# A gated MLP and a gated recurrence on one chip: convolution columns, last block, load order and weight rows

### What is the reference?

```python
# layer A
h = rms_norm(x, norm_w[0]); u, v, g = split(h @ w_in_A, 3)         # 3 x 2048 wide
v = layer_norm(gelu(v)).reshape(chunks of 128 tokens, 8 groups, 256)
s = causal(w_s) @ v + b_s                                          # per chunk and group
x = x + (gelu(u) * s * silu(g)) @ w_out_A
# layer B
h = rms_norm(x, norm_w[1]); xb, g = split(h @ w_in_B, 2)           # 2 x 1536 wide
xc = causal_conv4(xb) + conv_b
r = sigmoid(xc @ gate_a + ba); i = sigmoid(xc @ gate_x + bx)       # 12 heads of 128
a = exp(-8 * r * softplus(-lam))
hseq = scan(a, sqrt(1 - a * a) * i * xc)                           # along the tokens
x = x + (hseq * silu(g)) @ w_out_B
out = rms_norm(x, norm_f_w)
```

### What does the change do?

- The first three columns of a convolution tile are written from PSUM plus `hc` (which now holds the bias as well), before the other taps, in place of an addition behind them.
- In the last block no `halo` and no scan state are copied, and tiles get more buffers (convolution 4, its bf16 copy 4, tanh of i 7, square 5, tanh of g 4).
- Block 2's final norm goes behind the last tiles; the last output product is cut at 5 channel tiles, not 6.
- At the start GpSimd's weight loads wait for the first tile of x, and two small loads wait for the first weights; later loads of x wait for steps of the gate product.
- Slots of tiles, outputs and norms, and the order within a slot, are new.
- Weights in DRAM are rows of 4096, 6144, 1536 and 3072 float32 per partition, one row for each partition of a load, where all were pieces of 512.

```diff
+A_ROWS, IN_ROWS, GATE_ROWS, OUT_ROWS = 1, 1, 1, 1
...
-G_END = x_slot(NB - 1) + 6
+G_END = x_slot(NB - 1) + 8
...
-FSC_AT = by_slot((ob_slot(tb, 7) + 4 + j, (tb, j)) for tb in range(3) for j in range(4))
+FSC_AT = by_slot((ob_slot(tb, 7) + 4 + j if tb < 2 else TAIL + (13, 15, 15, 17)[j], (tb, j))
+                 for tb in range(3) for j in range(4))
...
-    a_pk_d = din("a_pk", [16, 8, 128, 512])
+    a_pk_d = din("a_pk", [16, A_ROWS, 128, 4096 // A_ROWS])
...
-    b_in_d = din("b_in", [4, 12, 128, 512])
+    b_in_d = din("b_in", [4, IN_ROWS, 128, 6144 // IN_ROWS])
...
+    THI2, AT2, AQ2, TG2 = [TH[0]] + far[0:2], at2, GU + far[2:3], [TH[1]] + far[3:4]
...
             load("A", 0, j)
+
+        w.wait_ge(d_vw[0], 16)
         e.dma_start(out=ws_raw[:, :, :], in_=a_w_s_d.rearrange("g t s -> t g s")).then_inc(d_ws, 16)
...
+                    if s < 2:
+
+                        w.wait_ge(s_G, 16 * s + X_AFTER[j])
...
+        w.wait_ge(d_x[FIRST_X], 16)
         for i in range(2):
             load_vw(i)
...
-                if tb >= 2:
-                    w.wait_ge(s_hca, tb - 1)
-                e.activation(out=halo[:, tb % 2, c, 0:3], in_=x_bank(m)[:, 509:512],
-                             func=AF.Copy).then_inc(s_halo, 1)
+                if m < ALONE:
+                    if tb >= 2:
+                        w.wait_ge(s_hca, tb - 1)
+                    e.activation(out=halo[:, tb % 2, c, 0:3], in_=x_bank(m)[:, 509:512],
+                                 func=AF.Copy).then_inc(s_halo, 1)
...
-                w.wait_ge(s_halo, m + 1)
+                if m < ALONE:
+                    w.wait_ge(s_halo, m + 1)
+
+                w.wait_ge(s_hcb, 1)
+                w.wait_ge(s_hca, tb)
+                e.scalar_tensor_tensor(out=xc_buf(m)[:, 0:3], in0=x_bank(m)[:, 0:3],
+                                       scalar=par[:, P_CW + 36 + c:P_CW + 37 + c], in1=hc[:, c, 0:3],
+                                       op0=ALU.mult, op1=ALU.add).then_inc(s_cvh, 1)
+                w.wait_ge(s_cvh, m + 1)
                 for t in (2, 1, 0):
...
-                w.wait_ge(s_cv, m + 1)
-                w.wait_ge(s_hca, tb)
-                w.wait_ge(s_z, 1)
-                e.tensor_tensor(out=XC[m % 2][:, 0:3], in0=XC[m % 2][:, 0:3], in1=hc[:, c, 0:3],
-                                op=ALU.add).then_inc(s_cvh, 1)
...
-                w.wait_ge(s_h, m + 1)
-                e.tensor_copy(out=hstate[:, m % NCB:m % NCB + 1], in_=thi_buf(m)[:, 511:512]).then_inc(s_hs, 1)
+                if m < ALONE:
+                    w.wait_ge(s_h, m + 1)
+                    e.tensor_copy(out=hstate[:, m % NCB:m % NCB + 1],
+                                  in_=thi_buf(m)[:, 511:512]).then_inc(s_hs, 1)
```

More of the change, by code:

```diff
@@ L56, in by_slot @@
     return out
-X_K = ((7, 9, 11, 13, 16, 18, 21, 23, 26, 29, 32, 35),
-       (8, 9, 11, 13, 16, 18, 21, 23, 29, 31, 33, 35),
-       (7, 8, 10, 14, 17, 18, 21, 24, 27, 29, 31, 33))
+X_K = ((10, 12, 14, 16, 18, 20, 22, 24, 27, 29, 31, 33),
+       (7, 9, 10, 13, 16, 18, 21, 24, 27, 29, 31, 33),
+       (9, 10, 12, 13, 16, 18, 21, 24, 27, 29, 31, 33))
 ALONE = 3 * NCB
@@ L86 @@
 EXP_AT = tile_slots(1, pair=3)
-GB_AT = tile_slots(2, pair=3)
-SQ_AT = by_slot((x_slot(m + 2 - m % 3) + 1 if m >= ALONE else x_slot(m | 1) + 3, m) for m in range(NB))
+GB_AT = tile_slots(3, pair=3)
+ROOTS = 3
+SQ_AT = by_slot((x_slot(m + ROOTS - 1 - m % ROOTS) + 1 if m >= ALONE else x_slot(m | 1) + 3, m) for m in range(NB))
 SCAN_AT = tile_slots(4, pair=4)
-Y_AT = tile_slots(5, pair=5)
-G_END = x_slot(NB - 1) + 6
-OB_K = (9, 11, 11, 12, 12, 13, 15, 15)
+Y_AT = tile_slots(5, pair=6)
+G_END = x_slot(NB - 1) + 8
+OB_K = (9, 10, 11, 12, 12, 13, 14, 15)
 def ob_slot(tb, i):
@@ L101 @@
 OB_AT = by_slot((ob_slot(tb, i), (tb, i)) for tb in range(3) for i in range(8))
[L103 to L106, removed]
-FSC_AT = by_slot((ob_slot(tb, 7) + 4 + j, (tb, j)) for tb in range(3) for j in range(4))
+HALF = 5
+PARTS = (HALF, 9, 10, 11, 12)
+PART_AT = by_slot((TAIL + (10, 11, 12, 12, 12, 13, 13, 14)[i], i) for i in range(8))
+FSQ_AT = by_slot((ob_slot(tb, 7) + 2 + j // 2 if tb < 2 else TAIL + (10, 11, 11, 11)[j], (tb, j))
+                 for tb in range(3) for j in range(4))
+FMS_AT = {ob_slot(tb, 7) + 4 if tb < 2 else TAIL + 12: tb for tb in range(3)}
+FSC_AT = by_slot((ob_slot(tb, 7) + 4 + j if tb < 2 else TAIL + (13, 15, 15, 17)[j], (tb, j))
+                 for tb in range(3) for j in range(4))
 def norm_slots(a, b, b_last):
@@ L114, in norm_slots @@
                    + [(SLOTS * (tb - 1) + a[j], ("A", tb, j)) for tb in range(1, 4) for j in range(4)])
[L117 to L121, removed]
+NSQ_AT = norm_slots((26, 29, 29, 29), (0, 1, 1, 1), (-4, -3, 0, 0))
+NSC_AT = norm_slots((31, 31, 32, 32), (3, 4, 6, 7), (-2, -1, 0, 1))
+NT_AT = norm_slots((32, 32, 33, 34), (5, 6, 6, 6), (0, 0, 1, 1))
+NMS_AT = dict([(SLOTS * (tb + 1) + 1, ("B", tb, 0, 4)) for tb in range(3)]
               + [(SLOTS * (tb - 1) + 29, ("A", tb, 0, 4)) for tb in range(1, 4)]
-              + [(SLOTS * 4 - 3, ("B", 3, 0, 2)), (SLOTS * 4, ("B", 3, 2, 2))])
+              + [(SLOTS * 4 - 3, ("B", 3, 0, 2)), (SLOTS * 4 + 0, ("B", 3, 2, 2))])
 class Waits:
@@ L168 @@
 LOAD_AT = by_slot((max(chunk_end_slot(CHUNKS[k]) for k in range(n - 3)), n) for n in range(4, len(CHUNKS)))
-WIN_AT = {36: 0, 44: 1, 50: 2, 53: 3}
+WIN_AT = {34: 0, 44: 1, 51: 2, 54: 3}
+GATES_AT = 32
+FIRST_X = 0
+X_AFTER = (3, 5, 5, 7)
 def psum_units():
@@ L225, in psum_units @@
             transposes_at(g)
+            x_tiles(g)
             gates_at(g)
@@ L231, in psum_units @@
             x_tiles(g)
+            g_tiles(g)
             transposes_at(g)
-            g_tiles(g)
-            gates_at(g)
             outputs_of_B(g)
             outputs_of_A(g)
+            gates_at(g)
         if g == 4 * SLOTS - 1:
@@ L280, in build_program @@
     win_at = R.at
-    winB = [R.take("winB%d" % i, [128, 3, 8, 2, 128], BF16) for i in range(4)]
-    waB = R.take("waB", [128, NCB, 128], BF16)
-    wxB = R.take("wxB", [128, NCB, 128], BF16)
+    winB = [R.take("winB%d" % i, [128, 6144], BF16) for i in range(4)]
+    waB = R.take("waB", [128, BW], BF16)
+    wxB = R.take("wxB", [128, BW], BF16)
+    stg_at = R.at
     stg = [R.take("stg%d" % i, [128, 4096], BF16) for i in range(4)]
+    xa_at = R.at
     xa = R.take("xa", [128, 5, D], F32)
@@ L296, in build_program @@
     biasT = R.take("biasT", [128, NCA, 128], F32)
+    wcT_at = R.at
     wcT = R.take("wcT", [128, 8, 128], BF16)
@@ L337, in build_program @@
     ones_m = U.take("ones_m", [128, 128], F32)
-    vw = [Region(at).take("vw%d" % i, [128, 8, 512], BF16)
+    vw = [Region(at).take("vw%d" % i, [128, 4096], BF16)
           for i, at in enumerate([win_at + 12288 * k for k in (1, 2, 3)] + [yTB_at])]
@@ L345, in build_program @@
     U = Region(vn_at + 3 * 4096)
-    AT2 = [U.take("AT2_%d" % i, [128, 512], F32) for i in range(2)]
+    at2 = [U.take("AT2_%d" % i, [128, 512], F32) for i in range(2)]
+    far = [Region(stg_at + 8192 * i + 6144).take("far%d" % i, [128, 512], F32) for i in range(4)]
+    U = Region(xa_at + 4 * 4096)
+    XC2 = [U.take("XC2_%d" % i, [128, 512], F32) for i in range(2)]
+    U = Region(wcT_at)
+    XCB2 = [U.take("XCB2_%d" % i, [128, 512], BF16) for i in range(2)]
     ps = [nc.alloc_psum_tensor("ps%d" % i, [128, 512], F32) for i in range(8)]
@@ L417, in build_program @@
     s_hca = sem("s_hca")
+    s_hcb = sem("s_hcb")
     s_cvh = sem("s_cvh")
@@ L508, in out_part, with buf, had, xc_buf @@
         return (i // 2, i % 2) if s < 3 else (i % 4, i // 4)
+    def buf(m, few, more):
+        return few[m % len(few)] if m < ALONE else (few + more)[(m - ALONE) % len(few + more)]
+    def had(m, few, more):
+        if m < ALONE + len(few):
+            return m - len(few)
+        return None if m < ALONE + len(few + more) else m - len(few + more)
+    THI2, AT2, AQ2, TG2 = [TH[0]] + far[0:2], at2, GU + far[2:3], [TH[1]] + far[3:4]
+    def xc_buf(m):
+        return buf(m, XC, XC2)
+    def xcb_buf(m):
+        return buf(m, XCB, XCB2)
     def thi_buf(m):
-        return THI[m % 4] if m < ALONE else (THI + [TH[0]])[(m - ALONE) % 5]
-    def thi_had(m):
-        return m - 4 if m < ALONE + 4 else None if m == ALONE + 4 else m - 5
+        return buf(m, THI, THI2)
     def at_buf(m):
-        return AT[m % 4] if m < ALONE else (AT + AT2)[(m - ALONE) % 6]
-    def at_had(m):
-        return m - 4 if m < ALONE + 4 else None if m < ALONE + 6 else m - 6
+        return buf(m, AT, AT2)
     def aq_buf(m):
-        return AQ[m % 2] if m < ALONE else (AQ + GU)[(m - ALONE) % 4]
-    def aq_had(m):
-        return m - 2 if m < ALONE + 2 else None if m < ALONE + 4 else m - 4
+        return buf(m, AQ, AQ2)
     def tg_buf(m):
-        return TG[m % 2] if m < ALONE else (TG + [TH[1]])[(m - ALONE) % 3]
-    def tg_had(m):
-        return m - 2 if m < ALONE + 2 else None if m == ALONE + 2 else m - 3
+        return buf(m, TG, TG2)
     def yB_buf(m):
```

(148 more changed lines are left out.)

33 lines of the change are left out of this document (16 added, 17 removed).

### What did one profiled run look like?

One profiled execution on the slowest core, in us unless ns is written; L12 is line 12 of the kernel. 1 busy time (PEld: TensorE's weight loads), 2 busy tenths in 40 slices (PEclk: granted clock), 3 DMA queues, 4 the chain that ended last, 5 costly groups with the idle time before them and its releaser, 6 DMA issues.

```text
span 914.7 us, 14987 instructions; the slowest of 8 cores (905.9 to 914.7 us)
## 1 busy us (share of the span) xinstructions
PE 792.8 (87%) x4716; PEld 459.7 (50%) x4716; DVE 596.2 (65%) x889; ACT 489.0 (53%) x767; POOL 367.0 (40%) x321
## 2 busy tenths in 40 slices
PE   1998999889899899999789899898887999976692
PEld 1443468434344576565334575465433468742361
DVE  1464552457977765655997864644699785577985
ACT  4232441477468637355568565452673665278752
POOL 4004441115566533024576434032474645015652
PEclk9898999999999999999999999999899999998997
DMA  9999999999747899775899989865959595400102
GB/s 181 162 178 206 145 152 212 169 158 201 110 69 109 124 178 175 165 115 68 121 227 151 137 157 166 171 90 67 166 112 205 83 184 70 71 1 23 70 2 92
DMA packets 103021, 119.79 MB, mean 131 GB/s; under 512 B 2464, under 2 KB 97568, under 8 KB 102944
## 3 DMA queue, kind: packets, MB, share of 16 engines
q0 software_dynamic: 78816, 79.43, 63.6%
q1 hardware_dynamic: 24128, 39.40, 14.4%
HBM read 183.57 MB, written 14.68 MB: 217 GB/s over the span
## 4 chain that ended last, share of the span: by engine, by line
PE 46%; DVE 22%; DMA 12%; issue 10%; ACT 6%; POOL 3%; DVEq 1%; another core or an unknown queue 0%; ACTq 0%; POOLq 0%; SPq 0%
PE ps L853 11%; PE ps L831 9%; PE ps L820 7%; PE ps L896 6%; DVE XC L1366 6%; PE ps L874 5%; PE ps L866 4%; DMA winB<-b_in 4%; DVE THI L1411 4%; DVE GU L1332 3%; DMA vw<-a_pk 2%; DVE TH L1328 2%; DMA x<-xa 2%; PE ps L806 2%; DMA stg<-a_pk 2%
## 5 line engine op out<-in xcount | busy, mean ns | idle before, releaser
L831 PE MATMUL ps<-hTA,stg 128*128 128x512 bf16 x1024 | 239.2, 387 | 25.6 <-DVE TH L1328 8.2
L831 PEld LDWEIGHTS ps<-hTA,stg 128*128 128x128 bf16 x1024 | 98.4, 99 | 147.1 <-issue 42.4
L1366 DVE SCALAR_TENSOR_TENSOR XC<-ps,par_sb,XC 128x511 f32<-128x511 f32 x144 | 107.6, 747 | 51.1 <-ACT halo L1115 40.5
L734 POOL TENSOR_TENSOR vn<-TH,GU 128x512 bf16<-128x512 f32 x64 | 90.2, 1409 | 121.8 <-DVE TH L1339 116.9
L853 PE MATMUL ps<-stg,vn 128*128 128x256 bf16 x1024 | 117.2, 275 | 7.1 <-POOL vn L734 4.3
L853 PEld LDWEIGHTS ps<-stg,vn 128*128 128x128 bf16 x1024 | 100.4, 98 | 24.0 <-issue 8.4
L866 PE MATMUL ps<-hTB,winB 128*128 128x512 bf16 x384 | 93.5, 388 | 11.3 <-DVE XC L1366 5.7
L874 PE MATMUL ps<-hTB,winB 128*128 128x512 bf16 x384 | 93.0, 395 | 1.2 <-DVE TG L1386 1.2
L647 POOL DMA_DIRECT2D stg<-a_pk x56 | 52.0, 931 | 85.8 <-PE ps L853 45.1
L748 POOL TENSOR_TENSOR AQ<-AT 128x512 f32<-128x512 f32 x42 | 46.4, 1122 | 91.3 <-ACT AT L1055 91.3
L1411 DVE TENSOR_TENSOR_SCAN THI<-AT,hstate,THI 128x512 f32<-128x512 f32 x46 | 74.8, 1626 | 4.0 <-POOL THI L717 3.4
(11 more groups left out here) (110 smaller groups left out, 1186.9 us busy)
## 6 DMA issues: line engine op xcount, KB each, us to landing
stg<-a_pk POOLq DMA_DIRECT2D x56, 1024.0 KB, 14.6
xa<-x SPq DMA_DIRECT2D x40, 512.0 KB, 9.3
stg<-b_out POOLq DMA_DIRECT2D x12, 768.0 KB, 10.0
x<-xa SPq DMA_DIRECT2D x12, 512.0 KB, 11.4
winB<-b_in POOLq DMA_DIRECT2D x4, 1536.0 KB, 34.9
out<-xa SPq DMA_DIRECT2D x12, 512.0 KB, 4.6
vw<-a_pk POOLq DMA_DIRECT2D x4, 1024.0 KB, 27.9
rt<-x SPq DMA_DIRECT2D x4, 512.0 KB, 9.6
```

The costliest lines, as they stand in the source:

```text
L734: e.tensor_tensor(out=vn[:, :, cc * 128:(cc + 1) * 128], in0=TH[cc % 2][:, :].rearrange("p (j t) -> p j t", j=4), in1=GU[cc % 2][:, :].rea ...
L831: ins = e.matmul(b[:, :], lhsT=wt[:, h, dk, n0:n0 + 128], rhs=hTA[:, dk, :], start=(dk == 0), stop=(dk == 7))
L1366: ins = e.scalar_tensor_tensor(out=XC[m % 2][:, sh:512], in0=x_bank(m)[:, 0:512 - sh], scalar=par[:, P_CW + t * 12 + c:P_CW + t * 12 + c + 1],
```

### How long did it take before?

| what | value |
|---|---|
| time, median of 3 runs | 913.93 us (910.26 to 915.71) |
| profiled execution: its time, its span | 916.25 us, 914.7 us |
| TensorE / VectorE / ScalarE / GpSimd busy | 792.8 / 596.2 / 489.0 / 367.0 us |
| TensorE busy in 0 to 50 us, 780 to 850 us, 850 to 915 us | 28.83, 55.66, 38.87 us |
| granted clock in those stretches | 0.93, 0.93, 0.89 of full |
| DMA packets | 103021, of which 97568 under 2 KB |

### What was predicted before the run?

TensorE was taken as nearly always busy from 50 to 780 us, with idling at the start and last stage. The sum was 913.9 - 4 (start) - 8 (last stage) + 2 (longer packets) = 904 us, range 888 to 923.

### Faster or slower?

The edit cost 2.0% of the run time.

The changed kernel took 931.1 us (median of 4 runs, 930.45 to 932.91) against 913.98 us for the kernel before: ratio 1.0196, 95% interval 1.0161 to 1.0231. It is slower by about 2%; 904 us was forecast, in a range of 888 to 923.

What follows compares the result with a forecast made beforehand.

Steps and rivals of the forecast that it cites:

- I charge 2 us for it: DMA queues: packets of x and of the spills may stand behind longer weight packets; 2 us added to the time.
- the other side: Queues taken in turn: spills some 30 us, not 11.4; 8 us uncovered per block change; 926 us; slower by over 0.5%: 0.23.
- the gains for 12 us: Start and last stage: the gains set against the spills' uncovered waits, forecast at 4 and 8 us.
- The start, forecast at 4 us: Wait of 22.30 us for first V weights: first x tile ahead, small loads behind, first matmuls 4 us sooner.
- the last stage, at 8 us: VectorE's 14.7 us wait for halo copies goes, 7.5 us of block 2's scalings move; with deeper buffers, 8 us gained.
- Little is to be had there: Middle, 50 to 780 us: TensorE is nearly always busy, so little to gain; no size given.
- The weights themselves gain little: Weights' queue: packets 4 to 12 times as long, but most of a packet's 118 ns goes with bytes; little gain.

### Why was the prediction wrong?

- **What decided: whole weight rows beside short pieces on the other DMA queue.** With all of the change but the weights back in pieces of 512, the kernel took 886.8 us, 0.9649 of before, where the whole change is 1.0196 of before: the rows cost 5.5% of 914, some 50 us, and turn a gain of 3.5% into a loss of 2%. Whole rows alone on the old kernel also cost 2% (1.0196), some 18 us; the other 30 us or so come only where the rows meet the rest of the change. In the traces the rows cost 28.8 us up to the end of block 0's work in layer A, where TensorE's wait for `w_s` (the causal weights of layer A) grew from 8.3 to 36.9 us, and 16.1 us in the next block, where a wait of 18.8 us for x came in; after that they gave back 0.7 us.
- **The mechanism.** A weights' packet takes 0.695 us in place of 0.118, and the other queue is served in turn with it, a packet each: while `w_s` was under way, from 26 to 56 us, either queue moved 660 packets. The load of `w_s`, in 64 runs of 512 B on each engine, took 47.7 us and held TensorE for 36.9; laid out in 8 runs of 4 KB, with nothing else touched, it took 13.0 us, and the kernel 904.1 us. With the quarter loads of x (a block's x brought back for the residual) and the spills (the sums between the layers, sent to DRAM) in runs of 4 KB too, all weight rows still whole, it took 890.7 us, and the span was 886.9 us against 884.7 with pieces of 512. The loss is thus undone from the other queue's side alone. The Trainium skill, page "DMA: Bandwidth & Descriptors", section "Queues, rings and completion order", says that an engine goes round the queues that have work, packet by packet. The traces agree on the turns, by the 660 packets of each queue. By the same sentence a packet typically holds 9 to 17 descriptors. Here each run of 512 B counts as a packet (24128 on the queue with 64 runs, 23232 with 8, a difference of 56 on each of 16 engines) and had a turn of its own: in the packet records from 26 to 56 us a `w_s` packet begins within 25 ns of the end of a weights' packet in 99 of 100 cases, where chance would give some 64. So the measurement decides.
- **The step that failed: "I charge 2 us for it".** The prediction saw that packets of x and the spills may stand behind longer ones, even priced it as the other side (a spill's 32 packets at eight times 118 ns, 30 us, total 926 us), and then charged 2 us without saying why 30 us would not come. The measured term is 44 to 50 us. That the other side's 926 us lies near the measured 931.1 is partly luck: it put some 8 us at each of three block changes, where the loss was 28.8 us up to the end of block 0's work in layer A, 16.1 us at the first change and nothing at the others, and it took the gains for 12 us, where they are some 30. Two things were left out. The price was put on the spills alone, whose median landing stayed at 10.5 us; a first victim was `w_s`, with twice a spill's packets, and the second the quarter loads of x, with 29.1 to 54.0 us at the first block against 11.6 to 16.5 with pieces of 512. And the small loads were put behind the first weights as a gain, without asking what they would share the engines with then: seven weight loads already given out, up to 56 long packets on each engine.
- **The start, forecast at 4 us, and the last stage, at 8 us, came out near in size, the first by luck.** With pieces of 512 the first product with V weights began 6.0 us sooner than before (18.6 against 24.6 us), then a wait of 8.3 us for `w_s` that was not there before took some of it back, and block 0 ended 4.3 us sooner. The last stage was 8.6 us shorter. What made up the 8.6 us was not isolated; the 14.7 us wait for the halo copies was mostly replaced by a 12.9 us wait for ScalarE's first tap.
- **"Little is to be had there" for the middle was wrong too.** With pieces of 512 blocks 1 to 3 are 2.1, 3.7 and 11.3 us shorter than before, 17.1 us in all, from the change without its rows. Which part of it brings that (slots, order within a slot, the write of the three columns) was not tried.
- **"The weights themselves gain little" was wrong in the engines' time.** It fell from 63.6% to 52.5% of the span, and the median landing of layer B's input weights from 34.9 to 13.7 us. But TensorE's waits for weights were short already, 15.1 us in all before and 1.2 us in the kernel after, so this could not pay for the rows.
- **The dose did not go evenly.** Weight rows of 2048 elements took 935.4 us, no better than whole rows: `w_s` landed after 35.8 us in place of 47.7, but the spills of the first block then met a full weights' queue and took up to 53.2 us. With whole rows and `w_s` in runs of 4 KB, giving the quarter loads such runs too did the same (spills up to 53.3 us, and 0.9953 of before, against 0.9825 without it). How many turns are lost depends on what the weights' queue holds when a transfer is issued, not only on the length of its packets.

### What carries over to other kernels?

When a bulk stream's pieces are made longer, count the packets per engine of every transfer on the other queues that runs beside it, and multiply by the new time of a bulk packet: 64 short pieces beside packets of 0.7 us are over 40 us, whatever their bytes, as long as the bulk queue has work. Lay small, urgent transfers out in few long runs, or keep the bulk in short ones; here either brought the kernel to about 0.97 of before. After mending one such transfer look at what it releases, for the next one then starts earlier, into the same full queue.

### What did the runs show of the hardware that was not expected?

- Two queues took turns packet by packet, whatever the bytes: 660 packets each from 26 to 56 us, 4.82 MB on one queue and 0.34 MB on the other.
- 512 KB took 13.0 us in 8 packets on each engine and 47.7 us in 64, on the same queue, at the same place and beside the same weights.
- Whole rows made the weights cheaper per byte: 79.43 MB took 0.636 x 16 x 914.7 = 9308 us of engine time before and 0.525 x 16 x 928.9 = 7803 us after.
- While TensorE stood for `w_s` the granted clock fell to 0.50, the lower of its two levels (1.2 GHz), and was 0.70 on the mean of the next 20 us, in the first seven of which TensorE still stood. Stretches of the kernel after (us; busy time of each engine, instructions; clock; DMA share; GB/s):

```profile
20.00:40.00 20.00, 10.48 (x55) 5.49 (x53) 2.63 (x5) 4.27 (x6) 0.00 (x0) 0.86 1.00 167
40.00:60.00 20.00, 0.00 (x0) 0.00 (x0) 0.00 (x0) 0.00 (x0) 0.00 (x0) 0.50 1.01 173
60.00:80.00 20.00, 12.67 (x48) 6.35 (x49) 7.74 (x13) 2.39 (x4) 1.22 (x3) 0.70 0.20 54
```

No engine does anything from 40 to 60 us while the DMA engines are full: the weights that fill them are not needed yet, and the 512 KB that are needed wait their turn.
